# Squared lengths of keys and queries taken on VectorE in 32x32 blocks instead of through TensorE turns

## What was changed

ScalarE now squares the finished tile where it lies, with features on the partitions, into a tile of its own. VectorE transposes the 32x32 blocks of the squares, which puts token t of a block on partition t mod 32 with one quadrant of the features in each quarter of the partitions, and adds along each row of 32. Three products with a constant matrix of ones where the partition numbers agree modulo 32 fold the four quadrants (keys 0 to 4, keys 5 to 7, all queries). Step sizes are then made for five and for three heads at a time instead of one, the queries' scale in four small operations. The turns of the values stay. GpSimd's eight decay adds no longer run in one go: every second one waits for a tile's conv_base.

Not shown are the new constant and its load, the renaming of one semaphore and the changed counts of waits.

```diff
@@ -75,6 +76,7 @@
     i, j = r[None, :], r[:, None]
     c[:, K_LV:K_LV + P] = (i // (2 * SUB) == j // (2 * SUB)) & (i // SUB % 2 == 1) & (j // SUB % 2 == 0)
     c[:, K_TRI:K_TRI + P] = j <= i
+    c[:, K_FOLD:K_FOLD + P] = i % SUB == j % SUB
     t = (np.arange(NT)[None, :, None] * P + r[:, None, None])
     n = np.arange(32)[None, None, :]
     ok = (n * CS + CB - 1 <= t) & (n < NC)
...
@@ -245,13 +247,15 @@
         TI = phase("delta_inv", 72, [DH, P])
         YB, GB = phase("block_inverse_T", 76, [SUB, SUB]), phase("block_a_T", 80, [SUB, SUB])
         OO, XX = phase("delta_o", 80, [DH, P]), phase("delta_x", 84, [DH, P])
-        GROW = phase("decay_sum_rows", 101.25, [P])
+        GROW = phase("decay_sum_rows", 101.125, [P])
+        FOLD = phase("fold_quadrants", 101.625, [P])
         LG = phase("decay_terms", 84, [DH, NT, P])
         BTMP = phase("block_tmp", 84, [SUB * SUB // 4])
         SS, KDT = phase("delta_state", 88, [DH, P]), phase("delta_k_dec", 92, [DH, P])
         SMR2 = phase("beta_rows", 92, [T])
         ML = phase("delta_level", 96, [DH, P])
         DC = phase("delta_cols", 100, [288])
+        SQK, SQQ = phase("k_squares", 80, [2, T]), phase("q_squares", 86, [2, T])
         Y2HI, Y2LO = phase("yb2_hi", 48, [KD, T], F32R), phase("yb2_lo", 64, [KD, T], F32R)
         PLHI, PLLO = phase("pool_hi", 80, [4, T], F32R), phase("pool_lo", 40, [4, T], F32R)
         PLW = phase("pool_w", 88, [4, P])
...
@@ -559,6 +563,11 @@
 
         FIRST_T = 5
         INVERSE_LOADS = (6, 12, 18, 24)
+        BPH = T // SUB
+
+        def squares(t):
+
+            return (SQK if t < 8 else SQQ)[:, t % 2, :]
 
         def square_slot(r, k):
 
...
@@ -870,6 +880,8 @@
             pool.wait_ge(sem("decay_terms"), 2)
             pool.dma_start(g_away.rearrange("o (r i) -> (o r) i", i=P), GROW[0:NT * DH, :]).then_inc(sem("sums_moved"), 16)
             for h in range(DH):
+                if h % 2:
+                    pool.wait_ge(sem("conv_base"), 16 + 5 + h // 2 + 1)
                 pool.tensor_tensor(LG[:, h], b3m(CST[:, K_CMT:K_CMT + P], NT), b3(of_head(dcol(D_L0), h), P), ALU.add)\
                     .then_inc(sem("decay_terms"), 1)
                 if h == 0:
...
@@ -1525,13 +1537,17 @@
             def turn(t):
 
                 pe.wait_ge(sem("conv_ready"), 16 + t + 1)
-                if 0 < t <= 16:
-                    pe.wait_ge(sem("squared"), t)
-                elif t > 16:
+                if t > 16:
                     pe.wait_ge(sem("v_tokens"), min(t - 16, 6))
                 for c in range(NT):
                     mm = pe.transpose(PS[:, 7 if t == 23 else 6, c * P:c * P + P], QKV[:, conv_slot(t), c * P:c * P + P], ID)
                 mm.then_inc(sem("turned"), 1)
+
+            def lengths_folded(t0, t1, at):
+
+                pe.wait_ge(sem("scaled_then_lengths"), 64 + t1)
+                pe.matmul(PS[:, 4, at:at + (t1 - t0) * BPH], FOLD[:], col(KCT + BPH * (t0 % 8), BPH * (t1 - t0)), start=True, stop=True)\
+                  .then_inc(sem("g_sums"), 1)
 
             def small_turned():
 
...
@@ -1624,7 +1640,13 @@
 
                 if t == 5:
                     decay_sums()
-                elif t in (10, 11):
+                elif t == 7:
+                    lengths_folded(0, 5, 0)
+                elif t == 19:
+                    lengths_folded(8, 16, 8 * BPH)
+                if t == 10:
+                    lengths_folded(5, 8, 5 * BPH)
+                if t in (10, 11):
                     kk(4 * t - 38)
                     kk(4 * t - 37)
                 elif t == 22:
...
@@ -1636,7 +1658,8 @@
 
                 if t == 1:
                     small_turned()
-                turn(t - 1)
+                if t > 16:
+                    turn(t - 1)
                 if t in (9, 10):
                     kk(4 * t - 36)
                     kk(4 * t - 35)
...
@@ -2323,14 +2346,12 @@
                 act.wait_ge(sem("conv_taps"), 16 + t + 1)
                 act.activation(QKV[:, conv_slot(t), :], QKV[:, conv_slot(t), :], ACT.Silu).then_inc(sem("conv_ready"), 1)
 
-            def lengths(t):
-
-                act.wait_ge(sem("turned"), t + 1)
-                sums = D_KSQ if t < 8 else D_QSQ
-                for c in range(NT):
-                    p = PS[:, 6, c * P:c * P + P]
-                    e = act.activation(p, p, ACT.Square, accum_out=dcol(sums + c * DH + t % 8, 1))
-                e.then_inc(sem("squared"), 1)
+            def conv_square(t):
+
+                act.wait_ge(sem("conv_ready"), 16 + t + 1)
+                if t > 1:
+                    act.wait_ge(sem("scaled_then_lengths"), 64 + t - 1)
+                act.activation(squares(t), QKV[:, conv_slot(t), :], ACT.Square).then_inc(sem("squared"), 1)
 
             def inverse_taken(c):
 
...
@@ -2379,8 +2400,10 @@
                 split_hi(act, pl, k + AHEAD)
                 if t:
                     conv_silu(t - 1)
-                if 0 <= t - 2 < 16:
-                    lengths(t - 2)
+                if 8 < t <= 16:
+                    act.wait_ge(sem("decay_masked"), DH)
+                if 0 < t <= 16:
+                    conv_square(t - 1)
                 small_steps(t)
                 conv_base(t)
             conv_silu(23)
...
@@ -3196,13 +3219,34 @@
                 dve.wait_ge(sem("decay_terms"), 2 + h + 1)
                 tt(QKM[:, :, h, :], QKM[:, :, h, :], LG[:, h], ALU.add).then_inc(sem("decay_masked"), 1)
 
-            def step_size(h):
-
-                dve.wait_ge(sem("squared"), h + 1)
-                k2, s2 = of_head(dcol(D_KSQ), h), of_head(dcol(D_S), h)
-                chained(ts(k2, k2, EPS, None, ALU.add))
+            def lengths(t):
+
+                sums = col(KCT + BPH * (t % 8), BPH)
+                turned = CST[:, K_CM:K_CM + T]
+                dve.wait_ge(sem("squared"), t + 1)
+                chained(dve.transpose(turned, squares(t)))
+                dve.tensor_reduce(sums, turned.rearrange("p (b j) -> p b j", j=SUB), AX, ALU.add).then_inc(sem("scaled_then_lengths"), 1)
+                dve.wait_ge(sem("scaled_then_lengths"), 64 + t + 1)
+
+            def folded(q, t0, t1, at):
+
+                return PS[SUB * q:SUB * q + SUB, 4, at:at + (t1 - t0) * BPH].rearrange("p (h c q) -> p c h q", q=P // SUB, c=NT)[:, :, :, q]
+
+            def step_sizes(h0, h1, folds):
+
+                dve.wait_ge(sem("g_sums"), folds)
+                k2, s2, b2 = (chunked(d)[:, :, h0:h1] for d in (dcol(D_KSQ), dcol(D_S), beta))
+                for q in range(P // SUB):
+                    cnt.mark(ts(k2[SUB * q:SUB * q + SUB], folded(q, h0, h1, h0 * BPH), EPS, None, ALU.add))
+                cnt.wait()
                 chained(dve.reciprocal(s2, k2))
-                tt(s2, s2, of_head(beta, h), ALU.mult).then_inc(sem("step_ready"), 1)
+                tt(s2, s2, b2, ALU.mult).then_inc(sem("step_ready"), h1 - h0)
+
+            def query_scales():
+
+                dve.wait_ge(sem("g_sums"), 4)
+                for q in range(P // SUB):
+                    cnt.mark(ts(chunked(PAR[SUB * q:SUB * q + SUB, QEP:QEP + 32]), folded(q, 8, 16, 8 * BPH), EPS * P, EPS * EPS * P, ALU.mult, ALU.add))
 
             def decayed_kk(h):
 
...
@@ -3237,29 +3281,26 @@
                     else:
                         tt(TT[c % 2][:, h4, :], TT[c % 2][:, h4, :], ps4(4 + a), ALU.subtract).then_inc(sem("inv_T_ready"), 1)
 
-            STEP_SIZES = {4: (0, 1), 5: (2,), 6: (3,), 7: (4,), 8: (5,)}
-            STEP_BEHIND = {8: (6,), 9: (7,)}
             MASKS, MASKS_LATE = {7: (0, 1), 8: (4, 5)}, {7: (2, 3), 8: (6, 7)}
             DECAYED, DECAYED_LATE = {10: (2, 3), 11: (6,), 12: (7,)}, {9: (0, 1), 10: (4, 5)}
             for t in range(24):
                 pl, k = conv_place(t)
                 split_lo(dve, pl, k + AHEAD)
                 small_parts(t)
-                for h in STEP_SIZES.get(t, ()):
-                    step_size(h)
+                if 2 <= t < 18:
+                    lengths(t - 2)
+                if t in (7, 10):
+                    step_sizes(*((0, 5, 2) if t == 7 else (5, 8, 3)))
                 for h in MASKS.get(t, ()):
                     masked(h)
                 for h in DECAYED.get(t, ()):
                     decayed_kk(h)
-                for h in STEP_BEHIND.get(t, ()):
-                    step_size(h)
                 if t == 13:
                     chained(dve.tensor_copy(chunked(col(EKD, 32)).unsqueeze(3), QKM[:, :, :, P - 1:P]))
+                if t == 20:
+                    query_scales()
                 if 13 <= t < 21:
                     decayed_qk(t - 13)
-                if t == 19:
-                    dve.wait_ge(sem("squared"), 16)
-                    chained(ts(col(QEP, 32), dcol(D_QSQ), EPS * P, EPS * EPS * P, ALU.mult, ALU.add))
                 if t >= 18:
                     value_rows(t - 18)
                 if t == 22:
```

More of the change, by code:

```diff
@@ L59 @@
 K_ALL = K_INV + 1
+K_FOLD = K_ALL
 def constants():
```

(17 more changed lines are left out.)

## What the kernel has to compute

```python
def l2_normalize(x):
    return x * lax.rsqrt(jnp.sum(x * x, axis=-1, keepdims=True) + L2_EPS)

def token_mixer(h, ...):
    proj = h @ mix_w_in
    xp, q, k, v, z, b_raw, a_raw, g_pool, g_dn = jnp.split(proj, MIX_IN_SPLITS, axis=-1)
    ...
    qkv = jax.nn.silu(causal_depthwise_conv(jnp.concatenate([q, k, v], axis=-1), conv_w))
    qkv = qkv.astype(jnp.float32).reshape(B, T, 3, DN_HEADS, DN_HEAD_DIM)
    qh = l2_normalize(qkv[:, :, 0]) * (DN_HEAD_DIM ** -0.5)
    kh = l2_normalize(qkv[:, :, 1])
    vh = qkv[:, :, 2]
    beta = jax.nn.sigmoid(b_raw.astype(jnp.float32))
    g = -jnp.exp(a_log.astype(jnp.float32)) * jax.nn.softplus(
        a_raw.astype(jnp.float32) + dt_bias.astype(jnp.float32))
    o = gated_delta_rule_chunked(qh, kh, vh, g, beta)
    ...
```

## The kernel as it stood

| what | value |
|---|---|
| time, median of 3 runs | 1886.01 us (1884.2 to 1886.02) |
| the profiled execution's own time | 1886.92 us |
| its span in the trace | 1885.3 us |
| granted TensorE clock, mean | 0.997 |
| TensorE busy | 1864.9 us (99%) |
| VectorE busy | 1017.1 us (54%) |
| ScalarE busy | 758.7 us (40%) |
| GpSimd busy | 230.2 us (12%) |
| mean of one VectorE split (w_lo, 128x1024) | 1283 ns, 304 of them |

### Its profile

One profiled execution on the slowest core, in us unless ns is written; L12 is line 12 of the kernel. 1 busy time (PEld: TensorE's weight loads), 2 busy tenths in 40 slices (PEclk: granted clock), 3 DMA queues, 4 the chain that ended last, 5 costly groups with the idle time before them and its releaser, 6 DMA issues.

```text
span 1885.3 us, 25774 instructions
## 1 busy us (share of the span) xinstructions
PE 1864.9 (99%) x9438; PEld 1550.6 (82%) x9438; DVE 1017.1 (54%) x1468; ACT 758.7 (40%) x1456; POOL 230.2 (12%) x286
## 2 busy tenths in 40 slices
PE   8999999999999999999999999999999999999998
PEld 6888878777888888888889788888888888888887
DVE  6687566765576753333336866456433763333332
ACT  5445534565333532223225753335323342222332
POOL 1111041000010400000011346153000100000010
PEclk9999999999999999999999999999999999999999
DMA  8866523211476333333333333212334333333331
GB/s 315 281 183 207 181 61 107 68 37 50 134 249 191 91 90 99 100 90 103 103 86 123 114 100 86 74 38 68 96 100 145 100 91 99 93 97 97 104 93 53
DMA packets 334361, 216.59 MB, mean 115 GB/s; under 512 B 24237, under 2 KB 318330, under 8 KB 333630
## 3 DMA queue, kind: packets, MB, share of 16 engines
q1 hardware_dynamic: 322150, 170.93, 31.4%
q0 software_dynamic: 11504, 40.79, 6.4%
q10 hardware_dynamic: 616, 3.67, 0.5%
HBM read 206.54 MB, written 7.89 MB: 114 GB/s over the span
## 4 chain that ended last, share of the span: by engine, by line
PE 95%; DVE 3%; ACT 1%; issue 1%; DMA 0%; DVEq 0%; SPq 0%; ACTq 0%
PE psum L436 27%; PE psum L438 27%; PE psum L437 26%; PE psum L1663 2%; DVE delta_qkv_T L2493 1%; PE psum L1465 1%; PE psum L1495 1%; PE psum L1356 1%; PE psum L1372 1%; PE psum L1476 1%; DVE w_lo L395 1%; PE psum L1556 1%; PE psum L1200 1%; PE psum L1199 1%; PE psum L1198 1%
## 5 line engine op out<-in xcount | busy, mean ns | idle before, releaser
L436 PE MATMUL psum<-act_hi,w_hi 128*128 128x512 f32 (+1 forms) x1632 | 651.3, 399 | 1.3 <-DVE act_lo L2493 0.8
L438 PE MATMUL psum<-act_hi,w_lo 128*128 128x512 f32 (+1 forms) x1632 | 634.1, 389 | 0.0
L437 PE MATMUL psum<-act_lo,w_hi 128*128 128x512 f32 (+1 forms) x1632 | 633.5, 388 | 0.0
L395 DVE TENSOR_TENSOR w_lo<-w_raw,w_hi 128x1024 fp32r<-128x1024 f32 x304 | 389.1, 1283 | 313.3 <-ACT w_hi L387 291.5
L387 ACT ACTIVATE w_hi<-w_raw 128x1024 fp32r<-128x1024 f32 x304 | 317.7, 1052 | 174.9 <-PE psum L438 166.5
L436 PEld LDWEIGHTS psum<-act_hi,w_hi 128*128 128x128 f32 x1632 | 307.3, 188 | 65.5 <-issue 4.5
L438 PEld LDWEIGHTS psum<-act_hi,w_lo 128*128 128x128 f32 x1632 | 307.1, 188 | 64.5
L437 PEld LDWEIGHTS psum<-act_lo,w_hi 128*128 128x128 f32 x1632 | 307.5, 188 | 60.2 <-issue 1.4
L436 PE MATMUL psum<-ffn_hi,w_hi 128*128 128x512 f32 (+1 forms) x396 | 145.8, 368 | 0.0
L438 PE MATMUL psum<-ffn_hi,w_lo 128*128 128x512 f32 (+1 forms) x396 | 144.8, 366 | 0.0
L437 PE MATMUL psum<-ffn_lo,w_hi 128*128 128x512 f32 (+1 forms) x396 | 144.8, 366 | 0.0
(11 more groups left out here) (408 smaller groups left out, 2354.0 us busy)
## 6 DMA issues: line engine op xcount, KB each, us to landing
w_raw<-in_ffn_w_in SPq DMA_DIRECT2D x88, 512.0 KB, 3.7
w_raw<-in_w_in SPq DMA_DIRECT2D x68, 512.0 KB, 3.8
w_raw<-in_mix_w_in SPq DMA_DIRECT2D x52, 512.0 KB, 3.7
ada_w<-in_ada_w POOLq DMA_DIRECT2D x48, 512.0 KB, 5.1
w_raw<-in_ffn_w_out SPq DMA_DIRECT2D x32, 512.0 KB, 3.7
late_ada_w<-in_ada_w POOLq DMA_DIRECT2D x24, 512.0 KB, 4.9
w_raw<-in_ffn_w_out SPq DMA_DIRECT2D x16, 384.0 KB, 3.2
w_raw<-in_w_branch_a SPq DMA_DIRECT2D x8, 512.0 KB, 4.5
```

Source lines behind the costliest of these rows:

```text
L395: dve.tensor_tensor(WLO[:, n % 4, :], RAW[:, n % 4, :], WHI[:, n % 4, :].bitcast(F32), ALU.subtract).then_inc(w_lo, 1)
L436: pe.matmul(out, whi, hhi, start=start, stop=False)
L437: pe.matmul(out, whi, hlo, start=False, stop=False)
L438: return pe.matmul(out, wlo, hhi, start=False, stop=stop)
```

## Timing with the edit

The kernel needs nearly the same time, 0.21% more.

The changed kernel takes 1890.26 us (median of 14 runs, 1888.17 to 1893.92) where the kernel before takes 1886.01 us in the same comparison (14 runs): a ratio of 1.0021, with a 95% interval of 1.0014 to 1.0029. The profiled execution has a span of 1888.9 us, against 1885.3 us.

What follows compares the result with a forecast made beforehand. The prediction took TensorE to bound the kernel in most of the changed stretch. Turns saved, folds and idle won gave 7.0 - 0.9 + 1.2 = 7.3 us, taken as 7.0: 1879.0 us, between 1874.0 and 1884.0.

Steps and rivals of the forecast that it cites:

- Behind tile 9 it fits: Past tile 9, VectorE's busy 4.26 us plus 1.4 us for a transpose and sum fits a tile of some 6.4 us.
- Sixteen turns, 7.0 us: TensorE's queue loses sixteen transposes of 0.44 us each, 7.0 us; three fold products add back about 0.9 us.
- early ones lost to VectorE: Some early transposes taken off TensorE gain nothing because VectorE is full, so the 7.3 us sum is taken as 7.0.
- half of the 2.4 us idle: Key tiles, 1060 to 1074 us: TensorE idles 2.4 us while VectorE is nearly full; half counted as won, 1.2 us.
- A length costs VectorE 1.4 us: For each tile VectorE gains a transpose and a sum, 128x512 each, at a mask add's 688 ns: 1.4 us.
- the long split: VectorE weight split of 6.20 us beside GpSimd's decay adds, 1.28 on average; pairing the adds should return some 4.9 us.
- worst case: GpSimd's pairs still stall splits: VectorE's stretch grows 9.2 us, only seven later turns (3.1 us) return; 1893 us, slower 0.06.

## Looking back

### Why the prediction was wrong

The prediction was 1879.0 us, in a range of 1874.0 to 1884.0; the kernel takes 1890.26 us, slower by 4.3 us.

**The main cause.** Taking the lengths off TensorE put a transpose and a sum of 1.4 us in front of VectorE's last decayed key product. On that product hang two transfers, GpSimd's inversion of the blocks and the loads of the inverse. Counted from ScalarE's scaled copy of the first of the 24 tiles, it came at 83.93 us, 2.75 us later than before (81.18): 1.46 us by the length in front of it, 1.29 us because the twelfth tile itself was late. TensorE then waited 3.5 us for the loads, and the low clock around the wait (0.90 and 0.86 in two windows of 7 us) took some more. With that product moved one tile earlier, and no work less, the kernel takes 1884.19 us: 6.1 us come back between the medians, 5.1 by the ratios to the kernel before, which is more than the whole loss. In the four kernels that had this wait (3.2 to 3.6 us) the time from the twelfth tile's copy to the end was 786.9 to 788.5 us; in the two with the product moved it was 781.5 us both times. That the change then still gains next to nothing (a ratio of 0.9994, 0.9984 to 1.0003) goes by the traces with the other wait, 7.4 us at the first key products; no run took that wait away without another in its place, so its price isn't shown.

**"Behind tile 9 it fits: 4.26 + 1.4 is 5.7 of a tile of some 6.4 us."** The prediction compared VectorE's busy time with the length of a tile, and this step failed. The sum was about right (VectorE was busy for 6.54 of 7 us there, 5.7 of 6.4 were expected), but a sum says nothing of what stands in front of what. In the kernel before, TensorE met the inverse without a wait. Now it came there 0.7 us earlier against the first tile's copy (142.9 instead of 143.6 us) and the chain began 2.75 us later: together 3.4 of the 3.5 us. Two smaller terms nearly cancel: from the product to the issue of the loads the chain took 60.2 us instead of 59.6, and before the change the loads were there some 0.5 us ahead of TensorE (an estimate, from the 2.3 us between that issue and TensorE's start after the change). Following the one chain that leaves VectorE there and comes back to TensorE 62 us later would have shown it.

**Sixteen turns, 7.0 us, "all in the queue of the bounding engine".** The prediction counted the turns taken off TensorE almost whole as time won, less 0.3 us for early ones lost to VectorE. The turns did go, but TensorE doesn't bound the first twelve tiles. There ten turns, 4.4 us, were saved, and yet the stretch took 78.0 us from the first copy to the twelfth instead of 76.8: the eighth mask add ended only some 0.5 us earlier than before (56.6 instead of 57.1 us behind the first tile's copy), so TensorE, with less to do, stood for 7.4 us waiting for it. Letting the first products wait for one mask instead of eight moved the wait to the next place that needs VectorE (6.2 us, kernel 1892.31 us); doing the last masks ahead of the taps, in the kernel with the earlier decayed product, split it into 5.3 and 3.5 us (1886.68 us). Only behind the twelfth tile did the turns pay: once the inverse came in time, 784.5 us became 781.5, where six turns are 2.6 us.

**"I count half of the 2.4 us idle as won."** The prediction expected a shorter wait of TensorE in the key tiles, from a balance of VectorE's work that left out the step sizes still to be made (1.3 us for five heads ahead of the last masks, 1.2 us for three behind them). It failed in sign: the longest wait there grew from 2.4 to 7.4 us, and it cost twice, since the clock fell with it. The first sixteen key by key products, before and after (TensorE in the order of time: start, length, what, the wait ahead of it):

```profile
1081.99 1.95 PE L1556 MATMUL psum<-delta_qkv_T 128*128 128x128 f32 x16
...
1080.08 3.79 PE L1572 MATMUL psum<-delta_qkv_T 128*128 128x128 f32 x16 [7.41 <-DVE delta_qk_T L2513]
```

They took 3.79 us after the wait, 1.95 us before the change. From their start to the twelfth tile's copy it is 21.4 us instead of 18.8, which ate the 1.3 us by which they started earlier (56.6 instead of 58.0 us behind the first tile's copy).

**What was right, and what was luck.** A length costs VectorE 1.4 us (0.70 + 0.69). The paired decay adds, every second one behind a tile's copy, do give the long split back: 6.20 us became 1.23, the pairs alone on the kernel before take 1883.51 us, and the lengths without the pairs 1893.76 us. That last number is close to the 1893 us that the prediction gave to its worst case, pairs that don't help; the pairs did help, and the kernel was slower all the same. The closeness is luck: that case had 9.2 us lost in the crowded tiles and some 2 us won behind them, and without the pairs 5.2 us were lost up to the twelfth tile's copy and 3.0 us more behind it.

The Trainium skill, page "SBUF — State Buffer", section "Who interferes with whom", says that a VectorE instruction with two inputs in SBUF and a GpSimd instruction that reads SBUF contend, while one with a single SBUF input, outside VectorE's two-port modes, isn't held up. The traces agree: splits and mask adds, both of whose inputs lie in SBUF, are stretched beside GpSimd (6.20 against 1.23 us, 2.46 against 1.29 us for two masks), and the taps, which read PSUM and one SBUF tile, take 0.76 us beside it or not.

**What stays open.** How much of the time up to the twelfth tile is VectorE's amount of work and how much the order in which masks, exponents, scaled copies and taps pass between VectorE and ScalarE, with GpSimd's eighth decay add, which waits for the ninth tile's copy. With VectorE's transposes left out that stretch took 76.1 us, 2.0 us less, where some 5 us of VectorE's work ahead of the masks had gone. With the last masks ahead of the taps VectorE stood 1.01 us for that eighth add. With the decay adds in one go that add came early, but the long split came back with it and the stretch took 82.0 us, so that doesn't settle it either.

### What to carry to other kernels

Work moved off the busiest engine pays only where that engine is the one waited for; elsewhere the time saved turns into a wait, and on TensorE both long waits here were paid again in clock. Before loading a half-idle engine, look for the instruction on it from which a long chain starts (a transfer, an inversion on GpSimd) and keep the new work behind that instruction, since busy shares don't show it. When a wait is taken away and comes back at the next semaphore of the same engine, stop moving waits and count that engine's chain.

### What the runs showed of the hardware

The cost of a TensorE hole goes on behind it: around the 7.4 us wait the granted clock was 0.57 and 0.70 in windows of 7 us, and around the 3.5 us wait 0.90 and 0.86; without the 3.5 us wait the traced kernel was 5.9 us shorter. The Trainium skill, page "TensorE: Matmul & The Clock Gate", section "What's actually happening", gives the clock two levels, 1.2 and 2.4 GHz. The trace agrees as far as products of the same shape show it: sixteen 128x128 products take 3.79 us directly behind the 7.4 us wait and 1.95 us where TensorE came without one, about twice as long, and 3.17 us directly behind the 3.5 us wait.

A 32x32-block transpose of 128x512 float32 on VectorE takes 0.70 us, and its sum along rows of 32 takes 0.69 us. TensorE's four 128x128 transposes of the same tile took 0.44 us of its queue, so the transpose moved to the engine on which it is dearer.

GpSimd adds that follow each other held a VectorE split until the row of them was over (6.20 us in the kernel before, where the split began at 1056.57 us, the adds ended at 1061.67 and the split at 1062.77; 6.22 us with the lengths on VectorE and the adds in one go), not for one add of 1.05 us. The same adds two at a time, started together with the taps, left the splits behind those taps at 1.23 us.
